# Spreading the preparation of an RWKV-7 recurrence over more scheduling rounds, and releasing its units at another point

### What is the reference?

```python
def rwkv7_prepare(pa, prm):
    ...
    w_raw = prm['w0'] + jnp.einsum('bsdl,dlc->bsdc', jnp.tanh(wl), prm['w2'])
    decay = jnp.exp(-jnp.exp(-jax.nn.softplus(-w_raw) - 0.5))
    iclr = jax.nn.sigmoid(prm['a0'] + jnp.einsum('bsdl,dlc->bsdc', al, prm['a2']))
    ...
    kk = (k * prm['k_k']).reshape(bn, s, A_HEADS, HEAD_DIM)
    kk = kk / jnp.maximum(jnp.sqrt(jnp.sum(kk * kk, axis=-1, keepdims=True)), 1e-12)
    k_dir = k[:, :, None, :] * (1 + (iclr - 1) * prm['k_a'])
    ...
def rwkv7_output(f, y, prm, dtype):
    ...
    bonus = jnp.sum(f['r'][:, :, None] * f['k'] * prm['r_k'], axis=(2, 4))
    ...
```

### What does the change do?

The reciprocals of the key norms come before the turned values and are split over two rounds, and the turned values get a round of their own. For pairs 1 to 3 a round is put between the scaling and the last step, and `(p, d)` is marked as prepared directly after the last step of its direction; before, `(p, 0)` was marked after the second direction's decay step, and `(p, 1)` after the step `rk`. The step `rk` waits for the rotation of direction 1 in place of the keys, and the squares no longer name the scaling of the pair before. `begun` makes 11 calls in place of 9.

```diff
@@ def prepare(p)
         step("prep norm", p)
         yield
+        for i in range(4):
+            step("prep recip", p, i)
+            if i % 2:
+                yield
         for q in range(2):
             take("v turned", p, q)
             step("prep v", p, q)
             give("v turned", p, q)
-        for i in range(4):
-            step("prep recip", p, i)
         yield
         for d in range(2):
             if p or not d:
@@
             step("prep decay", p, d)
             yield
-            if p and d:
-                prepared.add((p, 0))
             step("prep exps", p, d)
             yield
             step("prep scale", p, d)
-            if not p:
-                yield
+            yield
             if not p and not d:
                 prep_lora(p, 1)
                 yield
             step("prep last", p, d)
-            if not p:
-                prepared.add((p, d))
+            prepared.add((p, d))
             yield
         step("prep rk", p)
         yield
-        prepared.add((p, 1))
         take("bonus", p)
@@ def begun()
-        for _ in range(9):
+        for _ in range(11):
@@ def keys(e, q, p, d)
-            e.tensor_tensor(kb, kb, ka, ADD).then_inc(*q.tick(at("keys", p)))
+            e.tensor_tensor(kb, kb, ka, ADD).then_inc(*q.tick())
@@ def prep_rk(p)
-            ve.wait_ge(ve.last(), at("keys", p))
+            ve.wait_ge(ve.last(), at("prepared", p, 1))
@@ def prep_squares(p)
-            sc.wait_ge(sc.last(), at("pA", 4 + p), *prep_free(p), *([at("bonus", p - 1), at("scaled", p - 1, 1)] if p else []))
+            sc.wait_ge(sc.last(), at("pA", 4 + p), *prep_free(p), *([at("bonus", p - 1)] if p else []))
```

### What did one profiled run look like?

The page is one execution under the profiler, slowest core; times in us unless marked ns, Lnnn a source line. Parts: engine busy times, 40 slices in busy tenths (PEclk is TensorE's granted clock), DMA queues, the critical chain, the costliest instruction groups (busy, mean ns, idle before and its releaser), DMA issues.

```text
span 1926.6 us, 39346 instructions
## 1 busy us (share of the span) xinstructions
PE 1797.0 (93%) x16690; PEld 1486.7 (77%) x16690; DVE 1102.7 (57%) x1632; ACT 874.0 (45%) x1379; POOL 217.8 (11%) x220
## 2 busy tenths in 40 slices
PE   5998989989998899999998999899989999889998
PEld 3866667868886688888887776798878777679997
DVE  4357665466645744314436766666456476766884
ACT  4235644344432544214425356565343266546663
POOL 0000036325523000000001100010000000000120
PEclk8999989999999999999999999899989999999999
DMA  8442152322223323323223520365545633345553
GB/s 281 127 152 68 34 174 90 107 91 95 91 90 106 115 66 97 101 88 110 88 89 95 149 72 23 112 189 181 195 134 162 207 100 124 110 152 173 177 174 133
DMA packets 201660, 237.14 MB, mean 123 GB/s; under 512 B 14379, under 2 KB 158605, under 8 KB 201485
## 3 DMA queue, kind: packets, MB, share of 16 engines
q1 hardware_dynamic: 196555, 227.52, 37.3%
q10 hardware_dynamic: 4930, 7.11, 1.1%
HBM read 233.56 MB, written 1.05 MB: 122 GB/s over the span
## 4 chain that ended last, share of the span: by engine, by line
PE 77%; DVE 11%; ACT 6%; issue 2%; DMA 2%; SPq 1%; ACTq 1%; POOL 0%; DVEq 0%; POOLq 0%
PE bank L1646 18%; PE bank L1648 17%; PE bank L1647 17%; PE bank L1846 10%; DVE window L2153 3%; ACT window L2746 2%; PE bank L1701 2%; PE bank L1834 2%; DMA arena<-in_w_ada 2%; PE bank L1813 2%; PE bank L1825 1%; PE bank L1853 1%; PE bank L1817 1%; DVE arena L2223 1%; PE bank L2031 1%
## 5 line engine op out<-in xcount | busy, mean ns | idle before, releaser
L1648 PE MATMUL bank<-window 128*128 128x512 f32 (+1 forms) x1980 | 684.0, 345 | 0.0
L1647 PE MATMUL bank<-window 128*128 128x512 f32 (+1 forms) x1904 | 672.3, 353 | 0.0
L1646 PE MATMUL bank<-window 128*128 128x512 f32 (+1 forms) x1732 | 621.6, 359 | 21.7 <-DVE window L2153 5.7
L1648 PEld LDWEIGHTS bank<-window 128*128 128x128 f32 x1980 | 381.0, 192 | 45.2
L2153 DVE TENSOR_TENSOR window<-arena,window 128x2048 fp32r<-128x2048 f32 (+1 forms) x132 | 297.0, 2250 | 193.0 <-ACT window L2746 191.5
L1647 PEld LDWEIGHTS bank<-window 128*128 128x128 f32 x1904 | 367.9, 193 | 45.8 <-issue 0.5
L1646 PEld LDWEIGHTS bank<-window 128*128 128x128 f32 x1732 | 335.0, 193 | 79.7 <-issue 10.6
L2746 ACT ACTIVATE window<-arena 128x2048 fp32r<-128x2048 f32 (+2 forms) x252 | 310.9, 1234 | 183.1 <-DMA arena<-in_w_ff 51.3
L2746 ACT ACTIVATE arena<-bank 128x256 f32<-128x256 f32 (+1 forms) x264 | 114.5, 434 | 292.8 <-PE bank L1648 101.4
L1846 PEld LDWEIGHTS bank<-arena 64*64 64x64 f32 x5888 | 201.0, 137 | 32.2 <-issue 12.7
L1846 PE MATMUL bank<-arena 64*64 64x64 f32 (+1 forms) x5888 | 214.2, 227 | 10.0 <-ACT arena L2746 3.8
(11 more groups left out here) (296 smaller groups left out, 2032.6 us busy)
## 6 DMA issues: line engine op xcount, KB each, us to landing
arena<-in_w_ff SPq DMA_DIRECT2D x64, 1024.0 KB, 5.4
arena<-in_w_ada SPq DMA_DIRECT2D x48, 1024.0 KB, 6.3
arena<-in_w_in SPq DMA_DIRECT2D x23, 1024.0 KB, 5.1
arena<-in_w_ffn_up SPq DMA_DIRECT2D x22, 1024.0 KB, 5.1
arena<-in_w_ffn_down SPq DMA_DIRECT2D x10, 1024.0 KB, 5.1
arena<-in_w_in_even SPq DMA_DIRECT2D x9, 1024.0 KB, 5.4
arena<-in_w_out SPq DMA_DIRECT2D x8, 1024.0 KB, 5.2
arena<-in_w_in_odd SPq DMA_DIRECT2D x8, 1024.0 KB, 5.4
```

Source lines behind the costliest of these rows:

```text
L1646: e.matmul(o, rr(l[0]), rr(r[0]), start=start, stop=False)
L1647: e.matmul(o, rr(l[0]), rr(r[1]), start=False, stop=False)
L1648: return e.matmul(o, rr(l[1]), rr(r[0]), start=False, stop=stop)
```

### How fast was the old version?

| | |
|---|---|
| median of 3 runs | 1928.34 us (1920.48 to 1928.77) |
| profiled execution: its time, its span | 1928.77 us, 1926.6 us |
| TensorE matmul busy (PE) | 1797.0 us, 93% of the span |
| TensorE weight load busy (PEld) | 1486.7 us, 77% |
| VectorE (DVE), ScalarE (ACT), GpSimd (POOL) busy | 1102.7, 874.0, 217.8 us |
| mean granted TensorE clock | 0.971 of full speed |
| share of the chain that ended last | PE 77%, DVE 11%, ACT 6%, POOL 0% |

### Did it help?

Change in run time: +0.85%.

The changed kernel takes 1942.92 us (median of 4 runs, 1940.89 to 1945.31) against 1926.45 us before (4 runs, 1920.48 to 1928.77): a ratio of 1.0085, with a 95% interval of 1.0067 to 1.0101. It is slower by some 16 us. The profiled execution took 1941.12 us, with a span of 1939.1 us and a mean granted clock of 0.969 (before 0.971).

The account below looks back on a forecast made before the run. The prediction took TensorE to bound the recurrence stage, with some 28 us of gaps to win. Its terms, -5 + 6 us, summed to near nothing: 1928 us, range 1916 to 1939, within 0.5% at 0.61.

Parts of the forecast that it names:

- gains of 5 us: Recurrence stage: 3 us for pair 1's gap before the second decay scan, 2 to 3 us for pairs 2, 3 and reciprocals.
- waits of 6 us: Recurrence stage: TensorE waits up to 5 us once, perhaps 1 us per second direction; about 6 us less what other lanes fill.
- pair 1's first direction: First products on pair 1's tiles: GpSimd ends near 322 us, products started at 317.02; up to 5 us of TensorE waiting.
- the 10 us that it forecast: Pair 1's preparation: GpSimd's work moved later by some 10 us, to end near 322 us.
- about 1 us for each second direction: Second directions, whose release comes two rounds later: perhaps 1 us of TensorE waiting in each.
- its rival: Recurrence stage: GpSimd's backlog recurs, six waits of about 4 us with lower clock, 1948 us; slower by over 0.5%: 0.20.
- three rounds from the exponentials step to the old release of a first direction: Pairs 1 to 3: first units released three rounds after the exps step before; now two rounds after, directly behind the last step.
- a round as about 5 us: Recurrence stage: round length estimated from two modulation blocks two rounds apart, at 405.67 and 415.90.
- the change acts only in the recurrence stage: Claimed effects only at about 250 to 600 us, where four head pairs' preparation is woven into the units' matmuls.
- The gain of the spread for pairs 1 to 3: Recurrence stage: 5 us won from gaps of pairs 1 to 3 and reciprocals no longer in one block.
- The way to the other side: GpSimd's backlog recurs in three pairs, both directions: six waits of about 4 us, lower clock, 1948 us; slower: 0.20.

### Why was the prediction wrong?

The prediction put gains of 5 us against waits of 6 us and said 1928 us, no change. Measured were 1942.92 us against 1926.45, a loss of 0.85% (interval 0.67% to 1.01%).

In what follows a unit is the block of recurrence products for one head pair, direction and half; it can be planned once its pair and direction are released, that is, marked as prepared. A round is one piece of every strand in the plan.

- **The main cause.** The units of pairs 1 to 3 are now released directly behind GpSimd's last preparation step. Their first products therefore come up in TensorE's queue before GpSimd has finished the rotation that they read, and TensorE, taking them in order, stands still for it: 15.4 us in four waits (4.71, 3.32, 5.73 and 1.70 us), where the profile before lists none. With the old waits of the other steps restored, the same spread took 1940.83 us with the early release and 1920.90 us with the old one. So the release point alone costs 20 us. In the stage of these two kernels, 10.0 us of it are more gaps of TensorE and 5.1 us more busy time for the same matmuls at a lower clock. The measured loss is 16.5 us because 8 us were won elsewhere (below); the spread of pairs 1 to 3 and the new wait of `rk` add 1.8 and 2.1 us, neither clear of noise.
- **The step that failed: the size of these waits.** The prediction named them, and had pair 1's first direction right (up to 5 us; 4.71 measured): counted from the first products of the stage, GpSimd's end moved from 64.7 to 73.7 us (312.13 - 247.40 and 311.76 - 238.04), close to the 10 us that it forecast. But it allowed about 1 us for each second direction, where those of pairs 2 and 3 measured 3.32 and 1.70 us, and put the first directions of pairs 2 and 3 at nothing without a reason, where pair 3's became the longest wait, 5.73 us (before the change, GpSimd ended this rotation at 491.68 us and the products on it started at 506.61). Its own terms, 5 us and three times 1 us, make 8; it took 6, for what other work would fill. Measured were 15.4 us. A lower clock behind each wait stood in its rival only and not in its sum.
- **Why it was mis-sized.** The code has the rotation planned three rounds ahead of the old release in a first direction and two in a second; after the change it has none. The prediction counted three rounds from the exponentials step to the old release of a first direction, where the code has four, and took a round as about 5 us, from one place in the old trace. But a round is as long as the work in it. The modulation's blocks (L1698) come once in two rounds; ahead of pair 3's release two of them stand 4.33 us apart, 2.2 us a round, with little between (timeline of TensorE in the kernel after):

```profile
505.99 1.07 PE L1698 MATMUL bank<-arena 128*32 128x256 f32 x16
506.99 1.15 PE L1843 MATMUL bank<-arena 64*64 64x64 f32 x32
509.24 1.15 PE L1843 MATMUL bank<-arena 64*64 64x64 f32 x32 [1.11 <-ACT arena L2743]
510.32 1.07 PE L1698 MATMUL bank<-arena 128*32 128x256 f32 x16
511.32 1.96 PE L1843 MATMUL bank<-arena 64*64 64x128 f32 x32
519.02 2.82 PE L1843 MATMUL bank<-extra 64*64 64x64 f32 x48 [5.73 <-POOL extra L1629]
```

  GpSimd worked from 510.29 to 518.96 us on these tiles. TensorE had nothing left ahead of them after 513.3.
- **The stage was not the only place.** The prediction said that the change acts only in the recurrence stage. Pair 0's preparation runs earlier, beside the attention, and spreading it alone made the kernel 8.1 us faster (1919.07 against 1927.21 us). In the trace two transposes no longer wait in TensorE's queue ahead of a projection, whose products start at 144.85 us in place of 149.77, and TensorE is busy 7.19 us in place of 3.94 between 140 and 150 us. That the moved transposes and not the split reciprocals are the cause is read from the trace and wasn't tried by itself.
- **The gain of the spread for pairs 1 to 3 didn't come.** The prediction gave it 5 us. VectorE's idle time before pair 1's second decay scan did vanish, but with every wait and release of before, spreading pairs 1 to 3 as well took 1920.90 us against 1919.07 with pair 0 spread alone: nothing that shows.
- **The new wait of VectorE's step `rk` for the rotation, which the prediction left out,** is costly by itself: with it (and the two lines that go with it) added to the kernel with only pair 0 spread, that kernel took 1935.14 us against 1919.07. In the changed kernel it adds little, if anything (1942.92 with it, 1940.83 without; the intervals of the two ratios overlap). There TensorE's queue has by then waited for the same GpSimd instruction: `rk`, at 459.25 us for pair 2, finds it done since 450.95, and no wait before `rk` is listed for any pair. The two costs are one wait, met by whichever queue gets to it first, and here they didn't add.
- **The way to the other side that the prediction named,** GpSimd's backlog recurring in all pairs with a lower clock behind each wait, at 1948 us, is close to what happened: four waits in place of six. That its total is near as well is partly luck, as the 8 us won with pair 0 were not in it.

The Trainium skill's page "Perfetto Trace Analysis" says in its section on the Tensor Engine Instruction that the execution queues of ACT, DVE and GpSimd are strictly first in, first out, and that TensorE's may pull weight loads ahead of running matmuls. The traces agree as far as they show it: with the wait of `rk` added to the kernel with only pair 0 spread, VectorE idled 7.83 us ahead of `rk` and ran what stood behind it only then, and in the changed kernel none of TensorE's matmuls passed the products that waited 5.73 us.

### What carries over to other kernels?

Where one plan orders the queues of several engines, don't place a consumer right behind its producer's step if the producer is the slower engine: leave it as much work of its own ahead as the producer needs (here 8.7 us of GpSimd), counted in microseconds of that stretch and not in scheduling rounds. A release that comes sooner in the plan may only move the wait to the head of the queue that bounds the kernel, where it can hold up what stands behind it. When a bundled change loses, take it apart: here one part, worth 8 us, lay hidden under a loss of 20.

### What did the runs show of the hardware that was not expected?

Behind three of the four waits of TensorE the same matmuls also ran slower. Windows of the kernel after (start and end, length, busy time and count of PE, PEld, DVE, ACT and POOL, clock, DMA); first behind the waits of 4.71 and 3.32 us, then two rows behind the wait of 5.73 us, last behind the wait of 1.70 us:

```profile
312.00:317.00 5.00, 5.00 (x82) 5.00 (x82) 1.38 (x2) 1.37 (x3) 2.42 (x3) 0.59 0.00 0
451.00:456.00 5.00, 4.99 (x78) 4.99 (x80) 1.39 (x2) 1.12 (x3) 2.95 (x4) 0.50 0.02 3
...
520.00:525.00 5.00, 5.00 (x80) 5.00 (x78) 1.42 (x3) 1.36 (x3) 3.14 (x4) 0.57 0.02 3
525.00:530.00 5.00, 5.00 (x142) 4.69 (x137) 2.93 (x7) 0.00 (x0) 0.74 (x1) 1.00 0.02 3
...
553.00:558.00 5.00, 5.00 (x146) 5.00 (x148) 2.45 (x4) 2.38 (x6) 3.73 (x5) 1.00 0.13 44
```

Behind the 5.73 us of standstill the mean granted clock was 0.57 for 5 us, so mostly at the lower of its two levels, 1.2 GHz, and 80 matmuls ran where the next 5 us, at 2.4 GHz, held 142. The first 48 products took 2.82 us; in the kernel with the old release and the old waits, where the same 48 did not wait, they took 1.61. Behind the waits of 4.71 and 3.32 us the clock was 0.59 and 0.50, behind the wait of 1.70 us it was 1.00. An estimate from these rows: three stretches of 5 us at 0.55 on average lose 6.7 us of full speed, close to the 7.6 us by which TensorE's busy time in the stage grew.

GpSimd takes 1.26 us for the multiplication of the rotation, for which VectorE takes 0.69 us in pair 0 (timeline of VectorE in the kernel after):

```profile
237.29 0.69 DVE L1629 TENSOR_TENSOR arena<-arena 128x512 f32<-128x512 f32 x1
```

The Trainium skill's page "Trainium Architecture — The Big Picture" calls GpSimd 2 times slower than VectorE in streaming elementwise work (The five engines, in one table); here the ratio is 1.8.
